# A hybrid attention block: the attention gate's projection moved ahead of q's and k's features, as three products of rounded parts

## The diff under test

The gate's two blocks are cut into high and low parts like the others (26 halves in place of 22) and multiplied right after the convolution's turn to tokens. The order behind them is: the normed convolution's features, q's features, k's features (now both copied by VectorE), the scores of both tiles, and the pointwise product, whose first two products follow the scores. VectorE reduces the first tile's maximum before it takes the second tile's scores. GpSimd forms the low parts of the first pointwise halves and of the silu, VectorE those of the gate's last three halves. ScalarE takes over the second tile's head squares, and the places of several buffers change. The diff, cut to its core:

```diff
--- before.py
+++ after.py
@@ -2202,19 +2202,20 @@
                         for i in range(2))
         assert gate0 + T * D + 2 * T * MAPS * 8 <= BIAS0
         tap_rows = arena[0:TAPS + 3, qk0 + 2048:qk0 + 2048 + D]
-        tiles = [view(arena, 0, (MAPS, P)), view(arena, qk0, (MAPS, S))]
-        softT = xT[:].rearrange("p c s -> p (c s)").rearrange("p (b q) -> p b q", q=P)
+        x_place = xT[:].rearrange("p c s -> p (c s)")
+        tiles = [x_place.rearrange("p (m q) -> p m q", q=P), view(arena, qk0, (MAPS, S))]
+        softT = [view(arena, qk_T0 + D, (HEADS, P)),
+                 x_place.rearrange("p (b q) -> p b q", q=P)]
         y_attn = view(arena, qk_T0, (T, D))
         gate_conv = view(arena, gate0, (T, D))
         gate_attn = view(arena, 0, (T, D))
         gate1 = gainb[0][:]
-        centred = view(arena, qk0, (D,))
+        centred = x_place[:, 0:D]
         scratch = [y_attn[:, 1], gate_conv[:, 0]]
         silu_high = parts_at("hybrid_silu_high", "xn", 0, DC, S)
...
@@ -2274,10 +2275,13 @@
             eng.dma_start(tap_rows[0:TAPS], A["conv_dw_2"][0]).then_inc(taps_loaded, 16)
             for i, name in enumerate(("conv_dw_b_2", "conv_ln_g_2", "conv_ln_b_2")):
                 eng.dma_start(tap_rows[TAPS + i:TAPS + i + 1], A[name]).then_inc(taps_loaded, 16)
-            for half in cut_halves[BY_VEC:-1]:
+            for half in cut_halves[BY_VEC:BY_POOL] + conv_halves[0:3]:
                 eng.wait_ge(half_high, half.number)
                 eng.tensor_tensor(half.low, half.cut(wide[half.block % NS], half.k),
                                   half.high.bitcast(F32), ALU.subtract).then_inc(pool_low, 1)
+            eng.wait_ge(silu_high_set, 1)
+            eng.tensor_tensor(silu_low[:], acc, silu_high[:].bitcast(F32), ALU.subtract)\
+               .then_inc(silu_low_set, 1)
 
         def pe_part(pe):
...
@@ -2307,39 +2311,35 @@
             x_rest.append(ring_tail[(first + 3) % NS][:].rearrange("p (c s) -> p c s", c=DC))
             kT.append(ring[(first + 3) % NS][:, TAIL:TAIL + HALF].rearrange("p (h s) -> p h s",
                                                                             h=HEADS))
-            for k in range(22):
+            for k in range(26):
                 block = 1 + k // 2
                 cut_halves.append(Half(first + block,
                                        by_columns if block < 4 else by_rows, k % 2,
                                        places[k % 3], cut_halves[k - 3] if k >= 3 else None))
 
             kT_home = ring_tail[(first + 3) % NS]
-            for k, (place, left) in enumerate(((places[1], cut_halves[19]),
-                                               (places[2], cut_halves[20]),
-                                               (places[0], cut_halves[21]),
+            for k, (place, left) in enumerate(((places[2], cut_halves[23]),
+                                               (places[0], cut_halves[24]),
+                                               (places[1], cut_halves[25]),
                                                (kT_home, scores_read))):
                 conv_halves.append(Half(first + 14 + k // 2, by_rows, k % 2, place, left))
-            for k, (place, left) in enumerate(((out_places[0], weights_read),
-                                               (out_places[1], weights_read),
-                                               (places[1], conv_halves[0]),
-                                               (places[2], conv_halves[1]))):
+            for k, (place, left) in enumerate(((places[2], conv_halves[0]),
+                                               (places[0], conv_halves[1]),
+                                               (kT_home, conv_halves[3]),
+                                               (out_place, weights_read))):
                 out_halves.append(Half(first + 16 + k // 2, by_rows, k % 2, place, left))
+
+            conv_low = cut_halves[BY_VEC - 1].number + len(cut_halves) - BY_POOL + 1
 
             def half_parts(half):
                 k = cut_halves.index(half)
                 if k < BY_VEC:
...
@@ -2496,37 +2488,37 @@
             for block in range(8, 12):
                 split_projected(to_act, block, x_parts)
             conv_to_tokens(1)
+            for block in range(12, 14):
+                split_projected(to_act, block, x_parts)
+            wait(ln_ready, 1)
+            to_features(to_act, lambda t: convT[:, t])
             wait(qk_ready, OF_Q)
             to_features(to_vec, lambda t: qk[:, t].rearrange("p m d -> p (m d)"))
             wait(qk_ready, OF_K)
-            to_features(to_act, lambda t: qk[:, T + t].rearrange("p m d -> p (m d)"))
-            wait(qkT_set, 2)
-            scores(0)
+            to_features(to_vec, lambda t: qk[:, T + t].rearrange("p m d -> p (m d)"))
             wait(bias_loaded, 32)
             for n in range(2):
                 b = to_act.fill()
                 mm(ps[b][:], gate1_rows[:].to_broadcast([P, P]),
                    bias_rows[:, n * 512:(n + 1) * 512], start=True, stop=True)\
                     .then_inc(act_full, 1)
-            to_features(to_act, lambda t: convT[:, t], (ln_ready, 1), 8)
+            wait(qkT_set, 1)
+            scores(0)
             scores(1)
             scores_read.left_by = (vec_full, to_vec.n)
-            projected(to_act)
-            projected(to_act)
-            soft_to_keys(0, to_vec)
-            turned0.append((vec_full, to_vec.n))
             wait(silu_low_set, 1)
             conv_product(0, 0)
+            conv_product(1, 0)
+            release.append((vec_full, to_vec.n))
+            soft_to_keys(0, to_vec)
+            conv_product(0, 1)
             values(0)
-            conv_product(0, 1)
+            conv_product(1, 1)
+            release.append((vec_full, to_vec.n))
             soft_to_keys(1, to_act)
             weights_read.left_by = (act_full, to_act.n)
-            conv_product(1, 0)
...
@@ -2636,36 +2628,30 @@
             turned = qk[:, 0:T, :, 0:ROT]
             do(tt(turned, turned, every(qg[:, 0:ROT], T, MAPS), ALU.mult))
             turn(qk[:, 0:T])
-            last = cut_halves[-1]
-            wait(half_high, last.number)
-            tt(last.low, last.cut(wide[last.block % NS], last.k), last.high.bitcast(F32),
-               ALU.subtract).then_inc(qk_ready, 1)
             x = qk[:, T:2 * T]
             do(tt(x, x, along(ss[:, T:2 * T], HD), ALU.mult))
             do(tt(x, x, every(kg, T, MAPS), ALU.mult))
-            turn(x)
-            do(ts(ss[:, 0:T], ss[:, 0:T], HD ** -0.5, None, ALU.mult))
-            for c in range(0, HEADS, 2):
-                b = mine.take()
-                do(cp(qT[:, c:c + 2, :], view(ps[b], 0, (2, S))), vec_free)
-            e.sem_inc(qkT_set, 1)
+            vec_half(v, cut_halves[23])
             wait(convT_set, 4)
             do(tt(mean, sums[:, :, 0], sums[:, :, 1], ALU.add))
             do(ts(mean, mean, -1.0 / D, None, ALU.mult))
             v.ask()
-
-            def layer_norm():
-                v.answer()
-                do(e.reciprocal(var, var))
-                for t in range(T):
-                    do(ts(convT[:, t], convT[:, t], mean[:, t:t + 1], var[:, t:t + 1], ALU.add,
-                          ALU.mult))
-                e.sem_inc(ln_ready, 1)
-
-            for t in range(T):
-                if t:
-                    layer_norm()
-                    vec_half(v, conv_halves[0])
+            turn(x)
+            do(ts(ss[:, 0:T], ss[:, 0:T], HD ** -0.5, None, ALU.mult))
+            vec_half(v, cut_halves[24])
+            v.answer()
+            do(e.reciprocal(var, var))
+            for t in range(T):
+                do(ts(convT[:, t], convT[:, t], mean[:, t:t + 1], var[:, t:t + 1], ALU.add,
+                      ALU.mult))
+            e.sem_inc(ln_ready, 1)
+            vec_half(v, cut_halves[25])
+            for dst in (qT, kT[0]):
+                for c in range(0, HEADS, 2):
+                    b = mine.take()
+                    do(cp(dst[:, c:c + 2, :], view(ps[b], 0, (2, S))), vec_free)
+            e.sem_inc(qkT_set, 1)
+            for t in range(T):
                 for maps in bank_heads(t, MAPS):
                     b = mine.take()
                     dst = tiles[t][:, maps[0]:maps[-1] + 1:2, :]
@@ -2729,30 +2707,25 @@
                           y_high[:, 4 * k:4 * k + 4, at].bitcast(F32), ALU.subtract), vec_free)
                 e.sem_inc(y_vec, 1)
 
-            vec_half(v, conv_halves[1])
-            wait(silu_high_set, 1)
-            tt(silu_low[:], acc, silu_high[:].bitcast(F32), ALU.subtract).then_inc(silu_low_set, 1)
             v.answer()
             weigh(0)
-            vec_half(v, conv_halves[2])
+            conv_part(0, 0)
             vec_half(v, conv_halves[3])
-            keys(0)
+            conv_part(1, 0)
+            keys0()
             v.answer()
             weigh(1)
-            conv_part(0, 0)
             conv_part(0, 1)
```

(108 more changed lines are left out.)

3 lines of the change are left out of this document (removed).

## What the kernel has to compute

```python
proj = h @ w_in[l]                      # 256 x 1024 @ 1024 x 7168
ca, cb, q, k, v, gate_conv, gate_attn = jnp.split(proj, offsets, axis=-1)
# conformer_conv: 31 causal taps on a * sigmoid(b), layer norm, silu, @ w_pw2 + b_pw2
y_conv = conformer_conv(ca, cb, ...)
# diff_attention: q and k normed and turned; 8 heads with two softmax maps each,
# a = p[:, :, 0] - lam * p[:, :, 1]; a @ v; an RMS norm of each head
y_attn = diff_attention(q, k, v, ...)
merged = sigmoid(gate_conv) * y_conv + sigmoid(gate_attn) * y_attn
x = x + g1 * (merged @ w_out[l])
# then a mixture of 64 experts on x
```

## Where the time went without the edit

| | |
|---|---|
| time, median of three runs | 1519.21 us (1518.9 to 1519.42) |
| profiled execution: its own time / its span | 1515.62 us / 1513.9 us |
| busy: TensorE products / weight loads | 1477.8 us (98%) / 1055.0 us (70%) |
| busy: VectorE / ScalarE / GpSimd | 752.7 us (50%) / 575.4 us (38%) / 133.0 us (9%) |
| chain that ended last, by engine | PE 87%, DMA 4%, DVE 3%, ACT 3% |

### One profiled run, no edit

How to read it: one execution, slowest core, us unless ns; L and a number is a source line. 1 busy time by engine, 2 the same in 40 slices (tenths; PEclk the granted TensorE clock), 3 DMA queues, 4 the chain that set the end, 5 groups by cost and what they waited for, 6 DMA issues and landing times.

```text
span 1513.9 us, 28557 instructions
## 1 busy us (share of the span) xinstructions
PE 1477.8 (98%) x10948; PEld 1055.0 (70%) x10948; DVE 752.7 (50%) x1252; ACT 575.4 (38%) x946; POOL 133.0 (9%) x116
## 2 busy tenths in 40 slices
PE   8999999999999999999999989999999999999997
PEld 8999978767598799999797856774444444444442
DVE  5555537464573765554799986772222212121223
ACT  5333353133352543333647596232222222222221
POOL 3200010100000000000278500000000000000000
PEclk9999999999999999999999999999999999999999
DMA  9955475310653395643956413569999987988995
GB/s 326 320 171 175 152 265 178 111 58 1 215 189 136 129 320 189 203 164 135 317 170 215 172 56 113 190 255 395 358 411 412 387 298 291 380 310 335 407 349 211
DMA packets 153774, 358.33 MB, mean 237 GB/s; under 512 B 12639, under 2 KB 59951, under 8 KB 147248
## 3 DMA queue, kind: packets, MB, share of 16 engines
q1 hardware_dynamic: 150704, 352.48, 63.9%
q0 software_dynamic: 1792, 3.09, 0.7%
q10 hardware_dynamic: 1152, 1.07, 0.2%
HBM read 581.99 MB, written 1.11 MB: 385 GB/s over the span
## 4 chain that ended last, share of the span: by engine, by line
PE 87%; DMA 4%; DVE 3%; ACT 3%; SPq 1%; issue 1%; ACTq 0%; DVEq 0%
PE bank L708 15%; PE bank L3303 12%; PE bank L667 8%; PE bank L3331 6%; PE bank L2367 6%; PE bank L1120 5%; PE bank L3232 4%; PE bank L3212 3%; PE bank L1941 3%; PE bank L1958 3%; PE bank L2352 2%; PE bank L1437 2%; PE bank L2379 2%; DMA ring<-in_w_exp_down 2%; PE bank L688 2%; DMA ring<-in_w_exp_gu 2%
## 5 line engine op out<-in xcount | busy, mean ns | idle before, releaser
L781 DVE TENSOR_TENSOR w_low<-ring,w_high 128x2048 fp32r<-128x2048 f32 x60 | 137.4, 2292 | 78.0 <-ACT w_high L746 78.0
L746 ACT ACTIVATE w_high<-ring 128x2048 fp32r<-128x2048 f32 x60 | 114.6, 1913 | 64.3 <-PE bank L667 59.2
L3331 PE MATMUL bank<-ring,arena 128*32 128x512 f32 x768 | 116.5, 593 | 0.4 <-ACT xT L3596 0.2
L3331 PE MATMUL bank<-arena 128*32 128x512 f32 x256 | 115.8, 593 | 0.0
L3303 PE MATMUL bank<-ring,xT 128*32 128x512 f32 x768 | 113.3, 592 | 2.3 <-DMA ring<-in_w_exp_gu 1.5
L3303 PE MATMUL bank<-ring,xn 128*32 128x512 f32 x768 | 112.9, 592 | 2.1 <-DVE xn L3527 1.3
L3533 DVE SCALAR_TENSOR_TENSOR arena<-bank,arena 128x256 f32<-128x256 f32 x32 | 15.5, 483 | 196.4 <-ACT arena L3605 196.4
L3303 PE MATMUL bank<-arena,xT 128*32 128x512 f32 x256 | 113.0, 592 | 0.0
L3303 PE MATMUL bank<-arena,xn 128*32 128x512 f32 x256 | 112.5, 592 | 0.0
L2611 DVE SCALAR_TENSOR_TENSOR bank<-arena,sm,bank 128x256 f32<-128x256 f32 x232 | 91.1, 480 | 0.0
L3605 ACT ACTIVATE arena<-bank 128x256 f32<-128x256 f32 x32 | 12.3, 384 | 206.7 <-PE bank L3303 206.7
(11 more groups left out here) (651 smaller groups left out, 3124.8 us busy)
## 6 DMA issues: line engine op xcount, KB each, us to landing
ring<-in_w_exp_gu SPq DMA_DIRECT2D x256, 512.0 KB
ring<-in_w_exp_gu SPq DMA_DIRECT2D x66, 1024.0 KB, 5.9
ring<-in_w_exp_down SPq DMA_DIRECT2D x128, 512.0 KB
arena<-in_w_exp_gu SPq DMA_DIRECT2D x128, 512.0 KB
ring<-in_w_exp_down SPq DMA_DIRECT2D x33, 1024.0 KB, 9.0
arena<-in_w_exp_down SPq DMA_DIRECT2D x64, 512.0 KB
ring<-in_w_in SPq DMA_DIRECT2D x42, 768.0 KB, 6.1
ring<-in_ffn_w_gate SPq DMA_DIRECT2D x21, 1024.0 KB, 7.0
```

The source lines that it names most:

```text
L746: ac.eng.activation(high[:], raw_piece(s, p), ACT.Copy).then_inc(high_set[p], 1)
L781: v.eng.tensor_tensor(low[:], raw_piece((base + a) % NS, p), high[:].bitcast(F32), ALU.subtract).then_inc(low_set[p], 1)
L3331: ins = mm(ps[6 + n][r, :], hidT[:, j, r], down_of(g, i)[:, j, n * 512:(n + 1) * 512], start=j == 0, stop=j == 1, skip_group_check=True)
```

## Expected

TensorE was taken to bound the kernel, almost always on the hybrid block's chain of waits. A 7.3 us loss less gains of 5.5 and 0.5 us gave about 1.3 us more: 1520.3 us, range 1515.8 to 1523.8 us.

## Timing with the edit

New time over old: 1.0034, so close to no change.

The changed kernel took 1523.18 us (median of 7 runs, 1520.84 to 1526.11), the kernel before 1518.9 us on the same chips (7 runs, 1514.75 to 1519.42): a ratio of 1.0034, 95% interval 1.0021 to 1.0047. It is slower, by about 5.2 us by that ratio and 4.3 us by the two medians.

The account below looks back on a forecast made before the run.

Parts of the forecast that it names:

- the same within 0.2%: Whole kernel: time unchanged within 0.2%, chance 0.54, against 0.19 for faster and 0.27 for slower.
- gate by rounded parts: Gate's projection on TensorE: 96 products of rounded parts, 22.2 us, replace 27.66 us in full precision, saving 5.5 us.
- up to the last score: TensorE ahead of the last score: idle about 5.7 us against 6.2 us before, dummy products included, a 0.5 us gain.
- waits behind the last score: TensorE between second softmax and last output products: 8.8 us of waits where 1.5 us stood, a 7.3 us loss.
- squares on ScalarE that come late: Behind the second softmax: late ScalarE squares counted among the reasons for 8.8 us of TensorE waits, no separate size.
- the products behind those waits take what they took before: TensorE products behind the second softmax's waits: no added time forecast for slower products.
- The rival that the prediction named: Softmax not covered by 12.8 us of products; evictions, norms, squares queue further: 4 us more, 1524.5 us; slower overall 0.27.
- the gate's 27.66 us hidden the softmax completely: Hybrid block before the change: the gate's full-precision projection, 27.66 us, was said to cover the whole softmax.

## Looking back

### Why the prediction was wrong

The prediction called "the same within 0.2%" the likeliest and added up 1.3 us. Measured was 0.34% slower (0.21% to 0.47%). The time, 1523.18 us, lies inside the stated range, near its upper end.

The main cause of the measured outcome: with the gate's projection moved ahead of the scores, too little is left to run on TensorE while VectorE works off the second softmax's weights, the norms and the cuts of the output weights (a cut forms the low part of half a block). Between the last score and the features of the second tile (their transposition) TensorE has 41.3 us of work, where it had 68.2 us, and waits for 7.9 us, where it waited 0.3 us. VectorE's list from the second softmax's sums to the second tile's merge, 30.7 us with 0.2 us of waiting, now sets the end; before, VectorE waited there for TensorE, for 4.43, 5.45 and 1.89 us. After its two waits of over 4 us, one ahead of the last scores and one ahead of these features, TensorE runs at half clock. With a single 2.28 us cut of that list moved behind the merge the features started 2.0 us earlier, and the ratio to the kernel before went from 1.0034 to 1.0019 (3.6 us in the trace, the freed clock among it; the intervals of the two ratios overlap). That it was the moved projection that uncovered the list is read from the traces; no run put it back behind the scores.

TensorE's time from the convolution's turn to the next stage's first transposition went from 108.5 to 113.6 us in the traces, 5.1 us more, which is the whole outcome. Beside what was forecast (us):

| step | forecast | traces |
|---|---|---|
| gate by rounded parts, 27.66 us before | -5.5 | -4.8 |
| up to the last score: waits 4.3 to 5.8, 2.0 of dummy products gone | -0.5 | -0.5 |
| waits behind the last score | +7.3 | +6.4 |
| products at half clock | none | +3.3 |
| rest, spread over many products | | +0.7 |
| sum | +1.3 | +5.1 |

- **That the projection shrinks on the path: right.** 96 products took 22.9 us, 0.24 us each where 0.231 us was forecast. With the gate put back to full precision in its new place the kernel took 1527.32 us, a ratio of 1.0071 against 1.0034.
- **That the gain is lost to waits behind the last score: right, in place and in size.** Forecast were 8.8 us of waits, measured 7.9 us, the longest behind the cuts and the norm that the forecast named, ahead of the second tile's features. Its other reason, squares on ScalarE that come late, played no part: ScalarE was done with the second tile's at 958.7 us, and VectorE came to that norm at 961.3 us.
- **That the products behind those waits take what they took before: wrong, and the step that failed.** The forecast had priced every product by a row at full clock and had no term for products slowed by the waits that it counted beside them. The granted clock was 0.50 behind both waits of over 4 us; eight transpositions took 1.97 us where they take 1.16 us at full clock, and the last sixteen score products 3.91 us where each eight take 1.14 us. The Trainium skill, page "TensorE: Matmul & The Clock Gate", section "What's actually happening", says that TensorE has two clock levels, 1.2 and 2.4 GHz, set by how busy it has lately been; the trace agrees, with 0.50 behind the waits and 1.00 ahead of them.
- **How much of that counts.** With dummy products (no result used) filling most of the waits the clock stayed at 1.00, and the last output product ended 1.7 us earlier (ratio 1.0027, interval 1.0017 to 1.0038): of 3.3 us only about half reached the end, the rest was time in which TensorE would have waited for VectorE anyway. So the missing clock term is the largest single part of the miss, 1.7 of 3.8 us, and not all of it: at full clock the stretch was still 3.4 us longer than before, 2.1 us above the forecast.
- **The other 2.1 us.** At full clock the waits behind the last score were 8.6 us, as forecast. The gate's projection gained 0.7 us less, and the waits up to the last score were 6.5 us where 5.7 us was forecast: the last step of the first tile's maximum took 0.90 in place of 0.17 us, held by GpSimd's cut of the silu, which the forecast did not have. The rest, about 0.8 us, is spread over many products; no run took these apart.
- **The rival that the prediction named came near in number, but not as it was told.** It put a slower kernel at 1524.5 us, by 4 us more of waits behind the softmax. Those waits did not come: TensorE did not wait for the weights of either softmax, only 1.3 us for the copies of the second's, and its waits behind the last score were no longer than forecast. That the number is close is luck. (Nor had the gate's 27.66 us hidden the softmax completely, as the prediction has it: they ended at 921.2 us, and the second softmax's weights were formed from 923.3 us on.)
- **GpSimd's hold on VectorE ahead of the scores, which the forecast did not see, is not the cause.** Two of VectorE's products took 4.74 and 4.73 us in place of 0.42 us while GpSimd cut weights. With VectorE forming those two halves itself they took 0.42 us again, and the kernel took 1522.39 us, a ratio of 1.0038: nothing came back, as the gate's weights are cut just in time either way and the 0.78 us gained there was lost again in the one trace, to slow products and a longer wait of VectorE for TensorE behind them.
- **The place of the pointwise product is not the cause.** With its last part, 6.4 us, back at the end of the stretch, beside the cut moved behind the merge, the ratio was 1.0039: the waits only moved ahead of it, to 3.0 and 2.5 us.

What stays open: the 0.8 us spread over many products, and whether an order exists in which the projection by rounded parts still covers the softmax; that was not tried.

### What to carry to other kernels

A long product that looks like pure cost may be the cover under which another engine's list is worked off: before moving it, add up that list from the point where it starts to the point that TensorE needs, and see what is left to run beside it. When a forecast leaves waits on TensorE as long as those that were followed by half clock here (4.06 and 4.17 us; 2.44 us in some runs and not in others), price the products behind them at that clock too, and then ask whether that slow stretch stands on the path or under another engine's list. A cut or a copy that only a later product needs goes behind the merge that the next product needs.

### What the runs showed of the hardware

- **VectorE held by GpSimd.** VectorE's products of two operands in SBUF stood still until GpSimd's running instruction had ended. GpSimd's timeline of the changed kernel:

```profile
861.30 9.48 POOL L2280 TENSOR_TENSOR ring_low<-ring,ring_tail 128x2048 fp32r<-128x2048 f32 x2 [1.77 <-ACT ring_tail L615]
```

  Its two instructions run from 861.30 to 870.78 us. A product of VectorE (L2620) started at 861.57 us and took 4.74 us, the next (L2621) started at 866.34 us and took 4.73 us, against 0.42 us without GpSimd. The last step of the first tile's maximum, at 910.83 us, took 0.90 us and ended with GpSimd's cut of the silu, which ran from 907.18 to 911.70 us. Evictions with one operand in a bank were not held: the four masked scores, the last two of them under that cut, took 2.87 us, as before. The Trainium skill, page "SBUF — State Buffer", section "SBUF: two separate sides", says that a VectorE operation with two SBUF inputs and a GpSimd operation that reads SBUF take a shared port pair from each other for a whole instruction; the trace agrees.
- **Where the clock falls is not fixed by the program alone.** It fell behind the waits of 4.06 and 4.17 us in the changed kernel, and behind the 2.44 us wait between them it stayed full (1.00 from 956.8 to 962.7 us). With the one cut moved, the program up to that wait is the same and the wait is again 2.44 us, but the products behind it ran slowly (0.68 granted from 957.1 to 962.5 us).
